# Differential attention heads: where the first map is divided by its sum

## What was changed

The sum of the first map is inverted by VectorE as soon as that map's exponential is done, ahead of the last transposed group that VectorE copies. GpSimd multiplies the first map by it in place, in the two halves (512 and 768 columns) in which the maps are combined. The combination waits for each half and adds `-lam / sum2` times the second map. The output then needs no factor: the spreading, the transposed reciprocals, the two buffers and GpSimd's scaling of the outputs go, and ScalarE's copy, 128 columns in place of 256, writes the output where it is used.

```diff
             def weighted(pair):
                 j = place["pair", pair, 0]
-                pe.wait_ge(*S["rb_ready"](pair + 1))
                 turned_away(pe, j - 1)
-                pe.transpose(R_AT, rb[:, pair % 2, :], ident).then_inc(*S["r_ready"].inc())
...
             def pair_outputs(pair):
-                act.wait_ge(*S["r_ready"](pair + 1))
+                t, h = units[2 * pair]
                 act.wait_ge(*S["o_ready"](2 * pair + 2))
-                if pair >= 2:
-                    act.wait_ge(*S["o_scaled"](pair - 1))
-                act.activation(ro[:, pair % 2, :], ps[:, TB, 0:2 * P], ACT.Copy).then_inc(*S["kept_act"].inc())
+                act.activation(OA[:, h // 2, t * P:(t + 1) * P], O_AT, ACT.Copy).then_inc(*S["kept_act"].inc())
...
         @block.gpsimd
         def _(pool):
-            def scaled(pair):
-                t, h = units[2 * pair]
-                turned_away(pool, place["pair", pair, 0])
-                pool.tensor_tensor(OA[:, h // 2, t * P:(t + 1) * P], ro[:, pair % 2, P:2 * P], ro[:, pair % 2, 0:P], ALU.mult)\
-                    .then_inc(*S["o_scaled"].inc())
-
-            for pair in range(n // 2):
-                pool.wait_ge(*S["combined"](halves_combined(2 * pair + 1)))
-                if pair >= 2:
-                    pool.wait_ge(*S["r_ready"](pair - 1))
-                for e in range(2):
-                    ins = pool.tensor_copy(rb[:, pair % 2, 64 * e:64 * e + 64],
-                                           st[:, (2 * pair + e) % 4, 4:5].to_broadcast([P, HD]))
-                ins.then_inc(*S["rb_ready"].inc())
-                if pair:
-                    scaled(pair - 1)
-            scaled(n // 2 - 1)
+            for i in range(n):
+                pool.wait_ge(*S["recips"](i + 1))
+                for lo, hi in halves(i):
+                    one = P1[:, i % 3, lo:hi]
+                    pool.tensor_tensor(one, one, st[:, i % 4, 4:5].to_broadcast([P, hi - lo]), ALU.mult).then_inc(*S["rb_ready"].inc())
...
+            def reciprocal(i):
+                dve.wait_ge(*S["exps_0"](i + 1))
+                dve.reciprocal(st[:, i % 4, 4:5], st[:, i % 4, 2:3]).then_inc(*S["recips"].inc())
+
             def combine(i):
-                dve.wait_ge(*S["exps_0"](i + 1))
                 dve.wait_ge(*S["exps_1"](i + 1))
                 c = st[:, i % 4, :]
-                step(dve.reciprocal(c[:, 4:6], c[:, 2:4]))
-                step(dve.scalar_tensor_tensor(out=c[:, 6:7], in0=c[:, 5:6], scalar=lam[:, 5:6], in1=c[:, 2:3],
-                                              op0=ALU.mult, op1=ALU.mult))
-                for lo, hi in ((0, min(4, nk[i]) * P), (4 * P, nk[i] * P)):
-                    if lo < hi:
-                        one = P1[:, i % 3, lo:hi]
-                        dve.scalar_tensor_tensor(out=one, in0=P2[:, i % 2, lo:hi], scalar=c[:, 6:7], in1=one,
-                                                 op0=ALU.mult, op1=ALU.add).then_inc(*S["combined"].inc())
+                step(dve.reciprocal(c[:, 5:6], c[:, 3:4]))
+                step(dve.tensor_tensor(c[:, 6:7], c[:, 5:6], lam[:, 5:6], ALU.mult))
+                for x, (lo, hi) in enumerate(halves(i)):
+                    one = P1[:, i % 3, lo:hi]
+                    dve.wait_ge(*S["rb_ready"](halves_combined(i - 1) + x + 1))
+                    dve.scalar_tensor_tensor(out=one, in0=P2[:, i % 2, lo:hi], scalar=c[:, 6:7], in1=one,
+                                             op0=ALU.mult, op1=ALU.add).then_inc(*S["combined"].inc())
 
             for s in range(-1, n + 1):
                 if s + 1 < n:
                     maximum(s + 1, 0)
                     maximum(s + 1, 1)
-                for g in range(groups_of_act(s - 1) + 1, ng[s - 1]) if s >= 1 else ():
+                by_vector = range(groups_of_act(s - 1) + 1, ng[s - 1]) if s >= 1 else range(0)
+                for g in by_vector[:-1]:
+                    keep_group(dve, s - 1, g)
+                if 0 <= s < n:
+                    reciprocal(s)
+                for g in by_vector[-1:]:
                     keep_group(dve, s - 1, g)
                 if 0 <= s < n:
                     combine(s)
```

More of the change, by code:

```diff
@@ L1304, in stage_diff @@
     flat = ps[:].rearrange("p b n -> p (b n)")
-    st, rb, ro = w["st"], w["rb"], w["ro"]
+    st = w["st"]
     hT, raw, spill = gates["hT"], gates["raw"], gates["spill"]
@@ L1311, in stage_diff @@
     TB, GB = 6, 7
-    R_AT, O_AT = ps[:, TB, 0:P], ps[:, TB, P:2 * P]
+    O_AT = ps[:, TB, 0:P]
     pieces = [(4 * c + b, lo, hi) for c in range(2) for group in (gates["pieces"][0:2], gates["pieces"][2:])
@@ L1357, in full_units, with halves @@
         return sum(t < XT for t, h in units[:i + 1])
+    def halves(i):
+        return [(lo, hi) for lo, hi in ((0, min(4, nk[i]) * P), (4 * P, nk[i] * P)) if lo < hi]
     def halves_combined(i):
@@ L1532, in maximum @@
                 dve.wait_ge(*S[f"scored_{m}"](sum(parts[:i + 1])))
-                if m == 0 and i >= 4:
-                    dve.wait_ge(*S["rb_ready"]((i - 4) // 2 + 1))
                 dve.tensor_reduce(st[:, i % 4, m:m + 1], scored_at(i, m), AX, ALU.max, negate=True)\
                    .then_inc(*S[f"neg_max_{m}"].inc())
+            def reciprocal(i):
+                dve.wait_ge(*S["exps_0"](i + 1))
+                dve.reciprocal(st[:, i % 4, 4:5], st[:, i % 4, 2:3]).then_inc(*S["recips"].inc())
             def combine(i):
-                dve.wait_ge(*S["exps_0"](i + 1))
                 dve.wait_ge(*S["exps_1"](i + 1))
                 c = st[:, i % 4, :]
-                step(dve.reciprocal(c[:, 4:6], c[:, 2:4]))
-                step(dve.scalar_tensor_tensor(out=c[:, 6:7], in0=c[:, 5:6], scalar=lam[:, 5:6], in1=c[:, 2:3],
-                                              op0=ALU.mult, op1=ALU.mult))
-                for lo, hi in ((0, min(4, nk[i]) * P), (4 * P, nk[i] * P)):
-                    if lo < hi:
-                        one = P1[:, i % 3, lo:hi]
-                        dve.scalar_tensor_tensor(out=one, in0=P2[:, i % 2, lo:hi], scalar=c[:, 6:7], in1=one,
-                                                 op0=ALU.mult, op1=ALU.add).then_inc(*S["combined"].inc())
+                step(dve.reciprocal(c[:, 5:6], c[:, 3:4]))
[5 more added lines that the diff above has]
+                                             op0=ALU.mult, op1=ALU.add).then_inc(*S["combined"].inc())
             for s in range(-1, n + 1):
@@ L3851, in layer @@
             PT = [three[:, 0], three[:, 1], three[:, 2], later[:, 5 * NT * P:6 * NT * P].rearrange("p (b n) -> p b n", b=NT)]
-            work = {"st": v.enter_context(nc.sbuf_tensor(f"stat_a_{l}", [P, 4, 8], F32)),
-                    "rb": v.enter_context(nc.sbuf_tensor(f"rb_a_{l}", [P, 2, P], F32)),
-                    "ro": v.enter_context(nc.sbuf_tensor(f"ro_a_{l}", [P, 2, 2 * P], F32))}
+            work = {"st": v.enter_context(nc.sbuf_tensor(f"stat_a_{l}", [P, 4, 8], F32))}
             stage_diff(pr, queries, qk, V, P1, P2, PT, YT[:, 0:2, :], T["lam"], work, ident,
```

## The program it belongs to

```python
def diff_attend(q, k, v, lam):
    s = jnp.einsum('bqhmd,bkhmd->bhmqk', q, k).astype(jnp.float32) * (q.shape[-1] ** -0.5)
    p = jax.nn.softmax(s, axis=-1)
    a = (p[:, :, 0] - lam * p[:, :, 1]).astype(v.dtype)
    return jnp.einsum('bhqk,bkhd->bqhd', a, v)
```

## Where the time went without the edit

| | |
|---|---|
| median of 3 runs | 3718.05 us |
| the profiled execution's own time | 3719.09 us |
| its span | 3717.3 us |
| mean granted TensorE clock | 0.990 of full speed |
| TensorE (PE) busy | 3584.5 us, 96% |
| VectorE (DVE) busy | 2192.9 us, 59% |
| ScalarE (ACT) busy | 1276.3 us, 34% |
| GpSimd (POOL) busy | 1045.0 us, 28% |
| units of differential heads run | about 167 to 445 us and 1240 to 1512 us |

### Profiler output for the unedited kernel

The page is one execution under the profiler, slowest core; times in us unless marked ns, Lnnn a source line. Parts: engine busy times, 40 slices in busy tenths (PEclk is TensorE's granted clock), DMA queues, the critical chain, the costliest instruction groups (busy, mean ns, idle before and its releaser), DMA issues. The chain is left out here.

```text
span 3717.3 us, 52581 instructions
## 1 busy us (share of the span) xinstructions
PE 3584.5 (96%) x20084; PEld 2414.3 (65%) x20084; DVE 2192.9 (59%) x4339; ACT 1276.3 (34%) x2406; POOL 1045.0 (28%) x981
## 2 busy tenths in 40 slices
PE   7999998999999999999999999999989999999998
PEld 4656556798744655477987477556565686458743
DVE  4377455764775377457656652774378645754565
ACT  3255434632722355356325222763323211001100
POOL 2400154666642300356656140004054100000000
PEclk9999999999999999999999999999999999999999
DMA  5101241002021110110020301000001323542344
GB/s 195 49 18 44 85 149 62 2 18 76 2 83 68 51 41 18 57 35 2 18 76 35 113 24 46 23 1 23 23 24 57 114 91 122 195 164 86 113 177 151
DMA packets 108983, 253.77 MB, mean 68 GB/s; under 512 B 5216, under 2 KB 33888, under 8 KB 108352
## 3 DMA queue, kind: packets, MB, share of 16 engines
q1 hardware_dynamic: 102624, 230.28, 17.8%
q10 hardware_dynamic: 4816, 14.16, 1.0%
q0 software_dynamic: 1296, 5.97, 0.4%
HBM read 223.14 MB, written 27.26 MB: 67 GB/s over the span
## 5 line engine op out<-in xcount | busy, mean ns | idle before, releaser
L1003 PE MATMUL ps<-ring,hT 128*128 128x512 f32 (+3 forms) x1296 | 378.1, 448 | 8.2 <-DVE nrm_b L1184 2.9
L1003 PEld LDWEIGHTS ps<-ring,hT 128*128 128x128 f32 x1296 | 219.7, 193 | 145.3 <-issue 123.7
L1535 DVE TENSOR_REDUCE stat_a<-ps 128x1 f32<-128x1280 f32 (+1 forms) x144 | 190.6, 1365 | 154.0 <-PE ps L1381 154.0
L1433 PE MATMUL ps<-hT,ring 128*128 128x512 f32 (+1 forms) x640 | 280.2, 551 | 0.0
L1744 POOL TENSOR_TENSOR P_b<-P_b,stat_b 128x1280 f32<-128x1280 f32 (+1 forms) x108 | 227.9, 2132 | 176.8 <-DVE stat_b L1760 136.9
L2768 PE MATMUL ps<-Wd,const 128*128 128x512 f32 x384 | 185.6, 592 | 0.0
L1475 ACT ACTIVATE YT<-ps,stat_a 128x1280 f32<-128x1280 f32 (+1 forms) x144 | 176.6, 1232 | 25.4 <-DVE stat_a L1535 25.4
L2658 PE MATMUL ps<-Y 128*128 128x256 f32 x768 | 171.1, 379 | 0.9 <-DVE Y L2643 0.5
L1519 POOL COPY rb_a<-stat_a 128x64 f32<-128x64 f32 x72 | 14.7, 237 | 540.6 <-DVE YT L1548 540.6
L2658 PEld LDWEIGHTS ps<-Y 128*128 128x128 f32 x768 | 145.8, 190 | 21.3 <-issue 1.5
L2787 ACT ACTIVATE hid<-hid 128x1024 f32<-128x1024 f32 x32 | 33.8, 1057 | 318.7 <-DVE hid L2861 318.7
(11 more groups left out here) (583 smaller groups left out, 8015.6 us busy)
## 6 DMA issues: line engine op xcount, KB each, us to landing
ring<-in_w_down SPq DMA_DIRECT2D x32, 2048.0 KB, 7.8
ring<-in_w_up SPq DMA_DIRECT2D x16, 2048.0 KB, 8.5
ring<-in_w_in SPq DMA_DIRECT2D x14, 2048.0 KB, 8.2
adaw_b<-in_w_ada SPq DMA_DIRECT2D x16, 1024.0 KB, 5.2
ring<-in_w_out SPq DMA_DIRECT2D x6, 2048.0 KB, 7.9
ring<-in_w_in SPq DMA_DIRECT2D x6, 1536.0 KB, 6.9
gates<-const SPq DMA_DIRECT2D x32, 256.0 KB, 2.5
x<-res SPq DMA_DIRECT2D x16, 512.0 KB, 3.8
```

The costliest lines, as they stand in the source:

```text
L1003: mm = pe.matmul(ps[:, bank(n), 0:hi - lo], hT[:, k, t * P:(t + 1) * P], w[:, k, lo:hi], start=(k == 0), stop=(k == KC - 1))
L1433: mm = pe.matmul(ps[:, GB, 0:hi - lo], pr.view(i0 + c)[:, k, b % 4 * P:(b % 4 + 1) * P], hT[:, k, lo:hi], start=(k == 0), stop=(k == KC - 1))
L1535: dve.tensor_reduce(st[:, i % 4, m:m + 1], scored_at(i, m), AX, ALU.max, negate=True)\
```

## Forecast, written ahead of the run

The prediction took TensorE to set the pace. Minus 6 to 9 us for removed transposes and plus 7 to 18 us for delays and stage ends gave about +1 us: 3719 us, 8 times in 10 between 3709 and 3729.

## On the chip

Run time stayed within half a per cent, up by 0.31%.

The changed kernel takes 3727.78 us (median of 10 runs, 3725.26 to 3735.14), the kernel before in the same comparison 3717.91 us (10 runs). The ratio is 1.0031, 95% interval [1.0023, 1.0039]: about 10 us slower. That is a small loss, but clear of the noise.

What follows compares the result with a forecast made beforehand.

Steps and rivals of the forecast that it cites:

- TensorE sets the pace: In this stage TensorE is busy 17.98 of 18.00 us, so only work it drops or longer waits can move the time.
- The removed transposes of the reciprocals: On TensorE, one transpose of the reciprocals goes for each of 36 pairs: 0.17 to 0.25 us a pair, 6 to 9 us.
- The products take 1.0 and 1.5 us: GpSimd's multiplication of the first map in halves, estimated from its like products of 1041 ns (512 columns) and 1255 ns (640).
- The delayed combination pushes the maxima and the exponential: VectorE's combination ends 0.8 to 1.0 us later against about 0.8 us slack; the exponential slips 0 to 0.3 us every second unit.
- The reciprocal waits for the slipped exponential: On VectorE, the reciprocal waits in front of the copy TensorE needs before the weighted sums: 0.15 us more.
- Each stage's end grows by about 1 us: Added cost at the end of each stage, about 1 us, counted beside the 5 to 16 us given back.
- Minus 6 to 9 and plus 7 to 18 make about +1 us: The sum of removed and added time, about +1 us in the likeliest case, giving 3719 us.
- Contention of the two engines: GpSimd and VectorE both reading whole maps at once could make it 3727 us; no chance of its own given.

## Review

### Why the prediction was wrong

Forecast was practically no change, 3719 us with a range of 3709 to 3729 us; slower by over 0.2% had a chance of 0.28. Measured was 3727.8 us, slower by 0.31%. The time lies inside the range, close to its upper end; the direction was missed.

**The cause.** GpSimd's product over 768 columns of SBUF runs just when VectorE combines the first 512 columns, an operation with two inputs in SBUF, and VectorE is held until the product is done. That half took 1817 ns instead of 752. In the steps that begin without weighted sums TensorE transposes this half right after the scores; it had about 0.5 us to spare there and now stood idle 0.57 us, 34 times. Over the stages its idle time before these transposes rose from 7.7 to 25.9 us, 18.2 us, against a gain of about 8 us. Moving the reciprocal ahead of the maxima, so that the same products are over before the combination begins, removed the wait (7.0 us of idle time) and gave 3709.0 us, 8 us under the kernel before. Adding the same products to the kernel before, with nothing waiting for them, cost 29 us.

The Trainium skill, SBUF — State Buffer, "Who interferes with whom", states it as a rule: a VectorE instruction with two SBUF inputs contends with a GpSimd instruction that reads SBUF, because its second input comes through a read interface that the two share, and that sharing is an exclusive lock. The trace agrees: a one-column operation with two SBUF inputs took 1.50 us and ended within 0.02 us of GpSimd's product, while the reciprocal, with one input, kept its 0.15 us, the copy out of PSUM its 0.42 us, and the maxima over PSUM their 1.48 us.

Point by point:

- *TensorE sets the pace, and only its work and its waits count.* Right in the main. TensorE's idle time before the transposes rose by 18.2 us in the changed kernel and fell by 18.9 us (from 25.9 to 7.0 us) where the reciprocal came first, for 18.8 us of time. In the two slowest kernels some 3 us lie outside these waits: with the idle products added to the kernel before, 29 us of time stand against 26.2 us of waiting, and with the combination behind both products, 13 us against 10.2 us more than in the changed kernel.
- *The removed transposes of the reciprocals are worth 0.17 to 0.25 us a pair, 6 to 9 us.* Right, at the lower end for each pair. With the collision out of the way the changed kernel ran 8.1 us faster than the one before (7 to 16 us by the interval). Neighbouring pairs with 1280 keys came 0.17 us closer by the median (14.89 to 14.72 us), and the last pair of the second layer alone gave another 2 us (15.89 to 13.84 us behind its neighbour), which the forecast did not have.
- *The products take 1.0 and 1.5 us.* Right: 1.04 and 1.47 us.
- *The delayed combination pushes the maxima and the exponential, and 0.15 to 0.45 us a pair is given back there, 5 to 16 us.* This step failed, in the path and in the size. 18 us were given back, and in another place. In the changed kernel the exponential at 1309.58 still followed ScalarE's own copy (1309.09, 0.60 us long), not the maximum, whose first half was over at about 1309.3 (1307.79 plus 1.48). What was overlooked is the nearest reader of the combination: TensorE's transposes of the first group, which before began at 1316.42, about 0.5 us after their half was done (1315.16 plus 0.75).
- *The reciprocal waits for the slipped exponential, ahead of the copy that TensorE needs.* Wrong from the program: the reciprocal of a step belongs to the unit whose exponential was made in the step before. In the changed kernel it ran at 1310.58, before the running exponential was over, and the copy behind it then waited 0.30 us for TensorE.
- *Each stage's end grows by about 1 us.* It did not. The last pair of the second layer came 16.26 us behind its neighbour instead of 15.89 us; between the last output of the first layer and the first of the second there were 845.2 us instead of 846.1, and after the last output of all 2196.8 instead of 2197.3.
- *Minus 6 to 9 and plus 7 to 18 make about +1 us.* These terms reach from -2 to +12 us, and their middle is +5. No reason was given for +1. The measured +10 us lies within them, but not by the way they describe.
- *Contention of the two engines could make it 3727 us.* It was the case that came. It stood as a mere risk, outside the sum, and its price had no working, so that it agrees with the measured time is luck. Yet the program puts the second product and the first half of the combination side by side in every unit with 1280 keys. Entered as a term (the half waits for the rest of a 1.4 us product, about 1 us, less 0.5 us of slack, in about 34 steps) it gives some 17 us, and with the removals the right sign.

What stays open: where the 3 us outside TensorE's waits went in the two slowest kernels, and why the last pair of the second layer gained 2 us.

### What to carry to other kernels

Before work goes to GpSimd, lay its instructions beside VectorE's in time. A GpSimd product over SBUF was free beside maxima over PSUM, and held up a combination of two SBUF maps for as long as the product ran; here one moved instruction, the reciprocal, turned 10 us of loss into 8 us of gain. And when a result comes later, look for its first reader, not for its writer's next instruction: the bill came from TensorE's transposes, which had begun 1.3 us after the combination,, not from the maxima behind the combination.

### What the runs showed of the hardware

- An early start helps little beside a running product. Started 1.4 us earlier than in the kernel whose combination waited for both products, the first half was done only about 0.3 us earlier (per step, from TensorE's waits of 25.9 and 36.1 us over 34 steps).
- Even the smallest operation can be held. Multiplying one column by another took 0.16 us at the least and 1.26 us at the most in the changed kernel. With the idle products in the kernel before, the one-column operation there took up to 1.51 us instead of 0.22 us.
- VectorE need not get in between two products that follow each other. In that kernel a one-column operation started about 0.06 us before GpSimd's first product ended (1301.59 against 1301.65) and was still held until the second one ended, at 1303.07.
- GpSimd did not slow down in turn: 1039 to 1041 ns for 512 columns with the collision and without it, and 1466 to 1469 ns for 768, with the collision, with idle products, with the reciprocal moved and with both products awaited.
